# Attention's q moved ahead of RG's last unit, and the low halves of the weights kept in the pages they came in

**Trace summary.** The page is one execution under the profiler, slowest core; times in us unless marked ns, Lnnn a source line. Parts: engine busy times, 40 slices in busy tenths (PEclk is TensorE's granted clock), DMA queues, the critical chain, the costliest instruction groups (busy, mean ns, idle before and its releaser), DMA issues.

```text
span 269.1 us, 4354 instructions; the slowest of 8 cores (263.8 to 269.1 us)
## 1 busy us (share of the span) xinstructions
PE 250.6 (93%) x1496; PEld 166.8 (62%) x1496; DVE 108.6 (40%) x173; ACT 103.0 (38%) x161; POOL 16.4 (6%) x47
## 2 busy tenths in 40 slices
PE   5399999698999999999999999999978999999983
PEld 5278876577654446689888888865543332466642
DVE  0458355997969532289522516401423000000002
ACT  1469569981440507980421167171012111100001
POOL 3003710012010000000000000000000000000000
PEclk9779999999999999999999999999999999999997
DMA  5999998993599999971999999999999999999961
GB/s 71 296 318 339 345 353 284 356 321 138 197 276 317 339 340 331 358 269 32 311 304 334 343 331 348 335 296 322 325 360 331 351 314 307 327 350 342 335 269 41
DMA packets 22773, 79.75 MB, mean 296 GB/s; under 512 B 2784, under 2 KB 3040, under 8 KB 22752
## 3 DMA queue, kind: packets, MB, share of 16 engines
q1 hardware_dynamic: 22608, 79.45, 89.4%
q10 hardware_dynamic: 144, 0.02, 0.1%
HBM read 79.20 MB, written 0.26 MB: 295 GB/s over the span
## 4 chain that ended last, share of the span: by engine, by line
PE 64%; SPq 12%; DMA 9%; ACT 6%; issue 3%; DVE 3%; POOL 1%; DVEq 0%; ACTq 0%; POOLq 0%
SPq L306 12%; PE pown L1088 11%; PE pacc L1046 7%; DMA arena<-in_wu 6%; PE pacc L1047 6%; PE pacc L1048 6%; PE pacc L1185 3%; DMA par<-in_par 3%; PE pown L1061 3%; PE pc L1227 3%; PE pacc L1088 3%; PE pside L1227 3%; PE pacc L1108 2%; PE pown L1108 2%; PE pown L1048 1%
## 5 line engine op out<-in xcount | busy, mean ns | idle before, releaser
L1046 PE MATMUL pacc<-hhi,whi 128*128 128x512 f32 x96 | 39.6, 412 | 4.9 <-DVE wlo L706 4.6
L1047 PE MATMUL pacc<-hlo,whi 128*128 128x512 f32 x96 | 38.6, 402 | 0.0
L1048 PE MATMUL pacc<-hhi,wlo 128*128 128x512 f32 x96 | 38.4, 400 | 0.0
L1088 PE MATMUL pown<-arena 128*64 128x512 f32 x128 | 28.6, 596 | 0.3 <-ACT arena L656 0.3
L1108 PE MATMUL pacc<-arena 128*64 128x256 f32 x160 | 24.2, 381 | 0.9 <-DMA arena<-in_wu 0.8
L1046 PEld LDWEIGHTS pacc<-hhi,whi 128*128 128x128 f32 x96 | 18.7, 195 | 9.9 <-issue 6.1
L695 DVE TENSOR_TENSOR wlo<-arena,whi 128x1024 fp32r<-128x1024 f32 x15 | 18.2, 1218 | 16.3 <-ACT whi L434 16.3
L1088 PE MATMUL pown<-arena,hown 128*64 128x512 f32 x96 | 23.4, 600 | 0.0
L1007 DVE TENSOR_TENSOR arena<-pacc,gains 128x256 f32<-128x256 f32 x1 | 0.4, 423 | 55.7 <-ACT arena L650 55.7
L434 ACT ACTIVATE whi<-arena 128x1024 fp32r<-128x1024 f32 x15 | 15.6, 1054 | 17.0 <-PE pacc L1048 14.2
L1048 PEld LDWEIGHTS pacc<-hhi,wlo 128*128 128x128 f32 x96 | 18.7, 195 | 4.2
(11 more groups left out here) (269 smaller groups left out, 368.1 us busy)
## 6 DMA issues: line engine op xcount, KB each, us to landing
arena<-in_wu SPq DMA_DIRECT2D x139, 512.0 KB, 15.6
arena<-in_xs SPq DMA_DIRECT2D x4, 512.0 KB, 15.9
arena<-in_xt SPq DMA_DIRECT2D x3, 512.0 KB, 11.1
arena<-in_xt SPq DMA_DIRECT2D x2, 256.0 KB, 7.5
arena<-in_wu SPq DMA_DIRECT2D x2, 256.0 KB, 7.7
arena<-in_rgw SPq DMA_DIRECT2D x1, 512.0 KB, 16.9
gains<-in_gains SPq DMA_DIRECT2D x1, 512.0 KB, 17.1
x_tok<-in_xo SPq DMA_DIRECT2D x1, 256.0 KB, 16.4
```

What stands on the lines that cost most here:

```text
L1046: mm(bank, left[0], right[0], start=(k == 0), stop=False)
L1047: mm(bank, left[0], right[1], start=False, stop=False)
L1048: last = mm(bank, left[1], right[0], start=False, stop=(k == KT - 1))
L1088: last = mm(bank[OWN * half:OWN * half + OWN], tile, raw_tile(U)[:, 512 * half:512 * half + 512], start=(k == 0), stop=(k == n_k - 1))
```

**Timings so far.**

| what | before |
|---|---|
| time, median of 3 runs | 271.09 us |
| the profiled execution: its time, and the span of its slowest core | 270.76 us, 269.1 us |
| spans of the 8 cores | 263.8 to 269.1 us |
| TensorE busy | 250.6 us, 93% |
| VectorE, ScalarE busy | 108.6 us, 103.0 us |
| HBM read | 79.20 MB, 295 GB/s over the span |
| a weight unit of 512 KB, from issue to landing (median) | 15.6 us |

**Task.**

```python
h = rms_norm(x, g[0])
proj = h @ w_in                       # 1024 x (8 * 512 + 3 * 1024)
(rg_x, sb_q, sb_k, sb_v, hg_q, hg_f, hg_i, hg_g, gate_a, gate_b, gate_c) = split(proj)
y_a = rg_lru(causal_depthwise_conv(rg_x, conv_w, conv_b), ...)   # a_t, mult*i*x, scan over tokens
y_b = stick_breaking_attention(sb_q, sb_k, sb_v)                 # 8 heads of 64, causal
y_c = hgrn2_branch(hg_q, hg_f, hg_i, hg_g, lb, norm_gain)        # 4 heads, 128 x 128 state
merged = (sigmoid(gate_a) * (y_a @ w_branch[0]) + sigmoid(gate_b) * (y_b @ w_branch[1])
          + sigmoid(gate_c) * (y_c @ w_branch[2]))
x = x + rms_norm(merged @ w_out, g[1])
h2 = rms_norm(x, g[2])
x = x + rms_norm(square(relu(h2 @ w_up)) @ w_down, g[3])
```

**Modification.** The change does four things. Attention's q (an own tile) is computed ahead of RG's last full unit, and its weights are loaded in that order. HGRN's q is turned in the middle of RG's third unit instead of its second; levels 2 to 6, the recurrence's products and the key scores stand a place later in TensorE's list, and ScalarE copies attention's q earlier. The ring of low halves is gone: a low half is written over the unit's own page, which is free once the matmuls have read it, and the ring's four pages join the pages that weights land in; the table of places uses other estimates of when a page is free. On VectorE the four reads of the score sums stand between the recurrence's products, each one place earlier, the last ahead of the scans.

```diff
--- before.py
+++ after.py
@@ -32,8 +32,8 @@
 
 
 
-PLAN = ([("full", 5, range(4)), ("full", 0, range(1)), ("own", 4, range(4)), ("full", 0, range(1, 4)),
-         ("own", 1, range(4)), ("own", 7, range(4))]
+PLAN = ([("full", 5, range(4)), ("full", 0, range(1)), ("own", 4, range(4)), ("full", 0, range(1, 3)),
+         ("own", 1, range(4)), ("full", 0, range(3, 4)), ("own", 7, range(4))]
         + [("gate", (b, part), range(4)) for b in range(3) for part in range(2)]
         + [("val", 6, range(4)), ("full", 2, range(4)), ("full", 3, range(4))]
         + [("br", b, range(4)) for b in (0, 2, 1)]
@@ -42,6 +42,9 @@
 K_ORDER = (0, 4, 1, 5, 2, 6, 3, 7)
 W_RG, W_SQ, W_SK, W_SV, W_HQ, W_F, W_I, W_G = range(8)
 
+
+PACE = {"full": 5.7, "own": 1.1, "gate": 1.3, "val": 0.9, "br": 1.0, "out": 1.2, "up": 0.95, "dn": 0.9}
+SUMS = 14.0
 UNITS = {}
 STEP = []
 FULL_UNITS = []
@@ -50,9 +53,8 @@
     UNITS.setdefault((_kind, _what), _first)
     if _kind == "full":
         FULL_UNITS += range(_first, _first + len(_units))
-
-    _start = (STEP[-1] if STEP else 0) + (18 if _kind == "val" else 0)
-    STEP += [_start + (_u + 1) * (6 if _kind == "full" else 1) for _u in range(len(_units))]
+    _start = (STEP[-1] if STEP else 9.0) + (SUMS if _kind == "val" else 0)
+    STEP += [_start + (_u + 1) * PACE[_kind] for _u in range(len(_units))]
 NU = len(STEP)
 FULL_INDEX = {_u: _i for _i, _u in enumerate(FULL_UNITS)}
 U_K, U_V = (UNITS["full", w] for w in (W_SK, W_SV))
@@ -68,39 +70,37 @@
 
 
 N_PAGES = 46
-PG_HHI, PG_HLO, PG_WHI, PG_WLO = 0, 4, 8, 12
+PG_HHI, PG_HLO, PG_WHI = 0, 4, 8
 PG_XIN, PG_HGF, PG_RGXC, PG_HGB, PG_SBK, PG_SUMS, PG_SC = 16, 16, 16, 18, 18, 18, 19
 PG_XTOK, PG_FT, PG_GI, PG_SBV, PG_HID = 20, 24, 24, 24, 24
 PG_HGK, PG_STICK, PG_RGX, PG_RGU, PG_RGA, PG_RGW = 26, 26, 28, 30, 32, 34
 _LAST = STEP[-1] + 1
-OPEN = ([(p, -1, _LAST, None) for p in range(35, N_PAGES)]
+OPEN = ([(p, -1, _LAST, None) for p in (*range(12, 16), *range(35, N_PAGES))]
         + [(p, -1, STEP[FULL_UNITS[7]], None) for p in (28, 29)] + [(p, -1, STEP[U_GATE[0] + 3], None) for p in range(30, 34)]
-        + [(PG_HGB, STEP[U_SQ], STEP[U_K + 3], "b")]
+        + [(PG_HGB, STEP[U_G], STEP[U_K + 3], "b")]
         + [(p, STEP[U_GATE[0]], STEP[U_K + 3], "kd") for p in (26, 27)]
         + [(PG_RGW, STEP[U_GATE[4]], _LAST, "rgw")]
         + [(p, STEP[U_I], _LAST, "xtok") for p in range(20, 24)]
         + [(p, STEP[U_K + 1], _LAST, "ya") for p in (16, 17, 28, 29, 30, 31, 32, 33)]
-        + [(4 * i + u, STEP[U_V + u], _LAST, ("v", u)) for u in range(4) for i in range(4)]
+        + [(4 * i + u, STEP[U_V + u], _LAST, ("v", u)) for u in range(4) for i in range(3)]
         + [(p, STEP[U_BR[2]], _LAST, "av") for p in (26, 27)])
-
-
-def gone(U):
-
-    if U not in FULL_INDEX:
-        return STEP[U]
-    if U >= U_V:
-        return STEP[U_K + U - U_V] + 3
-    return max(STEP[U_GATE[4]] if U >= U_K else 0, 2 * U + 12)
 
 
 def landing_places():
 
     free = [[first, page, last, event, None] for page, first, last, event in OPEN]
     uses, places = {}, []
+    asked = 2.0
     for U in range(NU):
-        place = min((f for f in free if gone(U) <= f[2]), key=lambda f: (f[0], f[1]))
-        _, page, _, event, before = place
-        place[0], place[3], place[4] = gone(U), None, U
+        fits = [f for f in free if STEP[U] <= f[2]]
+
+        in_time = [f for f in fits if f[0] <= asked]
+        place = (min(in_time, key=lambda f: (f[2], f[0], f[1])) if in_time
+                 else min(fits, key=lambda f: (f[0], f[1])))
+        first, page, _, event, before = place
+
+        asked = max(asked, first) + (1.6 if U != 3 else 6.0)
+        place[0], place[3], place[4] = STEP[U], None, U
         uses[page] = uses.get(page, 0) + 1
         places.append((page, before, event, uses[page]))
     return places
@@ -135,8 +135,13 @@
         def raw_tile(U):
             return at(PLACES[U][0], 1024)
 
+        def low_tile(U):
+            return low_at[PLACES[U][0]][:]
+
         hhi, hlo = rounded("hhi", PG_HHI, [P, KT, S]), rounded("hlo", PG_HLO, [P, KT, S])
-        whi, wlo = rounded("whi", PG_WHI, [P, RING, 1024]), rounded("wlo", PG_WLO, [P, RING, 1024])
+        whi = rounded("whi", PG_WHI, [P, RING, 1024])
+
+        low_at = {page: rounded(f"low{page}", page, [P, 1024]) for page in sorted({PLACES[U][0] for U in FULL_UNITS})}
         xin, xtok = at(PG_XIN, KT, S), at(PG_XTOK, 4, D)
         hg_f, hg_b, f_t, hg_k = (at(p, 4, S) for p in (PG_HGF, PG_HGB, PG_FT, PG_HGK))
         rg_x, rg_m, rg_xc, rg_u, rg_a = (at(p, 4, S) for p in (PG_RGX, PG_RGX, PG_RGXC, PG_RGU, PG_RGA))
@@ -281,10 +286,7 @@
         def _(sp):
             def load_unit(U):
                 _, before, event, _ = PLACES[U]
-                if before in FULL_INDEX:
-
-                    sp.wait_ge(lo_dve, FULL_INDEX[before] + 1)
-                elif before is not None:
+                if before is not None:
                     sp.wait_ge(unit_used, before + 1)
                 elif event == "b":
 
@@ -528,11 +530,11 @@
 
             level_exp(1)
             level_exp(2)
+            copy_own(1, U_SQ)
             act.wait_ge(d_ready, 1)
             mark(a_.activation(f_t[:, :, 0:PREV], f_t[:, :, 0:PREV], ACT.Exp), d_exp)
             act.wait_ge(own_bk, 1)
             mark(a_.activation(qb[:], own_b, ACT.Exp), qb_exp)
-            copy_own(1, U_SQ)
             level_exp(3)
             act.wait_ge(unit_used, U_G + 4)
             mark(a_.activation(yc_tok[:], pown[:, 0, 0:256], ACT.Tanh, scale=half_rstd), g_tanh)
@@ -692,8 +694,8 @@
 
             def split_lo(F):
                 dve.wait_ge(hi_act, F + 1)
-                mark(v.tensor_tensor(wlo[:, F % RING], raw_tile(FULL_UNITS[F]), whi[:, F % RING].bitcast(F32),
-                                     ALU.subtract), lo_dve)
+                U = FULL_UNITS[F]
+                mark(v.tensor_tensor(low_tile(U), raw_tile(U), whi[:, F % RING].bitcast(F32), ALU.subtract), lo_dve)
 
             dve.wait_ge(par_in, 16)
             for k in range(KT):
@@ -703,7 +705,7 @@
                 if k < 2:
                     c = slice(512 * k, 512 * k + 512)
                     dve.wait_ge(*((hi_act, 1) if k else (hi_first, 1)))
-                    mark(v.tensor_tensor(wlo[:, 0, c], raw_tile(0)[:, c], whi[:, 0, c].bitcast(F32), ALU.subtract),
+                    mark(v.tensor_tensor(low_tile(0)[:, c], raw_tile(0)[:, c], whi[:, 0, c].bitcast(F32), ALU.subtract),
                          lo_dve if k else lo_first)
                 elif k % 2 == 0:
                     split_lo(k // 2)
@@ -889,6 +891,7 @@
                                  rstd_all[:, 0:2].unsqueeze(2).to_broadcast((P, 2, 256)), ALU.mult))
             mark(v.tensor_scalar(sc[OWN:P, 3], attn_t[OWN:P, :], rstd_all[OWN:P, 3:4], None, ALU.mult), sc_dve)
             recurrence_input(3)
+            gsum_part(0)
             dve.wait_ge(rg_act, 9)
             step(v.scalar_tensor_tensor(rg_m, rg_xc, 1.0, rg_m, ALU.add, ALU.mult))
             after()
@@ -896,18 +899,16 @@
             starts = [b.rearrange("p j (c n) -> p j c n", n=OWN)[:, :, :, 0] for b in (rg_a, rg_m)]
             step(v.tensor_tensor(starts[0], starts[0], first[:, 0:1].to_broadcast((P, 4, S // OWN)), ALU.mult))
             mark(v.tensor_tensor(starts[1], starts[1], first[:, 1:2].to_broadcast((P, 4, S // OWN)), ALU.max), rg_mult2)
-            gsum_part(0)
+            gsum_part(1)
             split_lo(8)
-            gsum_part(1)
+            gsum_part(2)
             dve.wait_ge(rg_mult, 1)
             step(v.tensor_tensor(rg_u, rg_u, rg_m, ALU.mult))
-            gsum_part(2)
             split_lo(9)
+            gsum_part(3)
             dve.wait_ge(dve_step, n["dve_step"])
             for j in range(4):
                 mark(v.tensor_tensor_scan(rg_m[:, j], rg_a[:, j], rg_u[:, j], 0.0, ALU.mult, ALU.add), rg_out)
-                if j == 1:
-                    gsum_part(3)
             split_lo(10)
             split_lo(11)
             dve.wait_ge(on_a, 1)
@@ -1033,7 +1034,7 @@
                         pe.wait_ge(*((lo_dve, 1) if kk else (lo_first, 1)))
                     if group == 0:
                         pe.wait_ge(h_lo, k + 1)
-                    w = [x[:, F % RING, 512 * kk:512 * kk + 512] for x in (whi, wlo)]
+                    w = [x[:, 512 * kk:512 * kk + 512] for x in (whi[:, F % RING], low_tile(FULL_UNITS[F]))]
                     h = [x[:, k] for x in (hhi, hlo)]
                     for j in range(4):
                         if kk == 1 and j == 2 and late:
@@ -1267,28 +1268,28 @@
             pe.wait_ge(h_lo, KT + 1)
             full_unit(1, 0)
             own_tile(0, U_HQ)
-            full_unit(1, 1, lambda: turn_q(0))
-            full_unit(1, 2)
+            full_unit(1, 1)
+            full_unit(1, 2, lambda: turn_q(0))
+            own_tile(1, U_SQ)
             level(0)
             full_unit(1, 3)
             level(1)
-            own_tile(1, U_SQ)
-            level(2)
```

(17 more changed lines are left out.)

**Predicted.** TensorE was taken to set the pace nearly everywhere after the first 62 us, with weight transfers tying at the end. Closed holes of 2.8 plus end waits of 1.0 gave 3.8 us, from 271.1 to 267.3 us, range 265.2 to 270.6.

**Outcome.** New time over old: 0.9856, so faster.

The changed kernel takes 266.99 us (median of 4 runs, 266.41 to 267.82) against 270.92 us (4 runs, 270.69 to 271.29): the ratio is 0.9856, with a 95% interval of 0.9824 to 0.9887, so 1.4% or 3.9 us faster. The profiled execution took 266.66 us, with a span of 264.9 us on its slowest core (3), where before it was 269.1 us on core 6. In some executions the cores of one die show a lower granted clock and take up to some tens of us longer; no ratio and no median here holds them, and of such an execution only the other cores are read.

A forecast was written before the change was run, and what follows sets the result against it.

The forecast's parts named there:

- Two holes of 2.0 and 0.8 us, to be added up.: TensorE's waits for the copy of HGRN's q and for GpSimd before the first level both close, for 2.8 us.
- that it takes the pages to bring the weights forward, by 4 to 6 us, and that TensorE needs this to keep its gain: Weight transfers: four low pages given to the pool land weights 4 to 6 us earlier, enough for TensorE's 2.8 us.
- "About 1 us" of waits at the end: TensorE's waits for weights at the end, 0.18, 0.58 us and smaller ones, go away, about 1 us in all.
- A few tenths on VectorE that the earlier reads avoid: Products coming a tile later relative to the score sums may cost VectorE a few tenths; earlier reads avoid this.
- One gate tile covers the scalings; the levels stay where they are: One 3.6 us gate tile between key scores and sums covers one or two short scalings; levels keep about their time.
- The strongest way to the other side: Full units hold pages through matmuls, the queue runs dry, attention's q or a late sum stalls TensorE: 272.5 us; slower 0.12.

**Why the prediction was right, and where its reasons were not.**

Forecast: 267.3 us from 271.1, as 2.8 us of closed holes and 1.0 us of weights landing in time. Measured: 266.99 from 270.92.

**The main cause** is that TensorE, busy 93% of the span, lost its two holes, the 2.0 us ahead of the turn of HGRN's q and the 0.8 us ahead of the first level: from HGRN's own tile to k's projection every core takes 81.6 us where it took 84.5 to 85.5. That is 3.2 of the 3.5 us by which the mean span of the 8 cores fell. With the order of the engines changed and the pages left as they were, the kernel took 0.9866 (0.9776 to 0.9957) of the time before, and that stage 81.6 us on every core; with the pages changed and the order left it took 0.9952 (0.9913 to 0.9990), and the stage was as before. VectorE's earlier reads of the score sums are part of that order: with them alone put back the stage took 83.8 us on six cores and 85.4 on two.

**Two holes of 2.0 and 0.8 us, to be added up.** The sum was right: the way to the first score sum became 3.0 us shorter on the cores whose clock had not fallen there, from 66.9 to 63.9 us. It was silent on how the two moves (the turn a unit later, attention's q ahead of the level) depend on each other. With only the turn of HGRN's q put later, TensorE's wait for the first level grew from 0.8 to 3.0 us, and the kernel became slower, 1.0058 (1.0021 to 1.0095). With the turn early and attention's q ahead of the level, the wait of 2.0 us stayed and that of 0.8 went, and the way to the first score sum took 66.1 us; its one usable time, 270.31 us, shows no gain by itself. The level is ready when ScalarE, VectorE and GpSimd have come that far, and the 3.7 us of attention's q are what fills the time until then; only with them does the late turn save anything.

**The step that failed: that it takes the pages to bring the weights forward, by 4 to 6 us, and that TensorE needs this to keep its gain.** The weights did land earlier: they kept TensorE waiting at 262 us on the slowest core before, and after the change the transfers end about 255 us. Counted from HGRN's own tile the last weights land 4.5 us earlier, in the mean of the 8 cores. But with the order of the engines changed and the pages as before it was 4.5 us too, and with the pages alone only 2.0. With the order alone the time from the first down matmul to the last norm's sum was 29.3 us on seven cores of eight, as with the whole change. The stretch of 6.4 us at 62 us in which the transfers stood at a share of 0.20 to 0.54 was filled by either alone (0.98 to 1.07 by the order, 0.93 to 1.02 by the pages). What the pages added to the order is a smaller stall at 110 to 124 us (share 0.73 to 0.93 against 0.39 to 0.63), which TensorE doesn't wait for. Alone they gave 0.5%: the waits for the last weights on the cores that started last. On top of the order no gain is measurable (0.9856 against 0.9866, with intervals of 0.3% and 0.9% to either side; mean spans 262.7 against 262.9 us).

Nor does what the transfers gain in one stretch reach the end whole. On the slowest core the transfers lost 12 us before in the three stretches at 62, 110.5 and 124.5 us and about 3 after, but from 150 to 165 us the share fell from 1.00 to 0.86, 2 us. There the queue waits up to 14.1 us for a matmul of the value projection, 6.2 before: as I read it, the queue is further ahead and must wait longer for the same point of TensorE's list.

Why the order filled the first stretch I only argue: attention's q gives its four pages back at 61 us instead of 72, and the queue issues in order, so what blocked behind them moves. It isn't the turn of HGRN's q: with that alone put later the stretch stayed (0.26 to 0.51). No run separates the earlier tile from the new list of loads.

**"About 1 us" of waits at the end.** In the down projection the three cores that started last lost 1.5 to 1.8 us before and none after, a mean of 0.6 over all cores. The term was the right one for the slowest core, and a little small. Part of it was given back elsewhere: six cores ran the first matmuls of the up projection at half clock, where four did before, for 0.3 us in the mean.

**The total fits better than its terms, and that is luck.** The measured gain of 3.9 us has an interval of 3.1 to 4.8. In the profiled executions the slowest core is another one before than after, and its 4.2 us less are a start 1.0 us earlier, 3.1 us up to k's projection and 1.8 us in the down projection, less 1.7 us of half clock in the up projection. The prediction had neither the first of these nor the last.

**A few tenths on VectorE that the earlier reads avoid.** This term was mis-sized. With these four reads in their old places TensorE waits 1.9 us ahead of the third score sum, and the kernel takes 0.9941 of the time before instead of 0.9856. The trace of before had it. On the slowest core the first read (VectorE) ended at 115.9 us and the third sum (TensorE) began at 117.4:

```profile
115.25 0.68 DVE L881 TENSOR_TENSOR arena<-pc,par 128x512 f32<-128x512 f32 x1
117.42 3.62 PE L1227 MATMUL pc<-arena 128*128 128x256 f32 x16
```

So there were 1.5 us to spare, and the sums were to come about 3 us sooner against an unmoved recurrence.

**One gate tile covers the scalings; the levels stay where they are.** Right. On core 0 key scores begin 56.6 us after HGRN's own tile before and 57.1 after, and TensorE shows no wait for the scalings.

**The strongest way to the other side** was that full units hold their pages through their matmuls and the queue runs dry. The queue does wait for such matmuls now, up to 12.6 us at a time on the slowest core, but its share from 20 to 62 us is 0.96 as before, and TensorE waits for no weight.

**What to carry to other kernels.**

A hole is closed only if the work put into it is long enough to reach the moment at which the chain of the other engines is ready: find that moment first, since a wait that is only moved comes back at the next point where the engines meet. When one engine's list is shortened ahead of a chain that stays, work out for each read between them how much it was early; here, with 1.5 us of slack against 3 us of shift, four small reads left in their places would have cost 2.2 us of the 3.2 gained up to k's projection. And when transfers are held back by pages that the busy engine frees, they come forward with that engine; more pages are only worth what is still waited for then.

**What the runs showed of the hardware.**

TensorE's clock fell after short holes, and not on every core. Before the change, on core 1, the 2.1 us wait for the copy of HGRN's q (until 48.4 us) was followed by matmuls at a granted clock of 0.50, that is 1.2 GHz. The third number from the end is that clock:

```profile
50.00:52.00 2.00, 2.00 (x6) 1.52 (x6) 1.56 (x4) 1.91 (x3) 0.00 (x0) 0.50 1.01 375
52.00:54.00 2.00, 2.00 (x10) 1.62 (x9) 1.90 (x2) 2.00 (x4) 0.00 (x0) 0.94 1.07 317
```

On core 6 the same wait left it at 1.00. Where the clock fell there, the way from HGRN's own tile to k's projection took 0.9 us more (85.4 and 85.5 us on two cores against 84.5 to 84.7); after the hole of 3.0 us that the turn put later made by itself, it fell on six cores of eight, for 1.5 to 2.9 us more. So what a hole of 2 to 3 us cost here is its length, and on some cores half as much again or nearly as much again. The same is seen behind the two norms at about 200 us, where TensorE waits 0.7, 1.4 and 0.3 us in a row. The slowest core after the change:

```profile
200.00:201.00 1.00, 1.00 (x5) 0.36 (x3) 0.00 (x0) 0.00 (x0) 0.00 (x0) 0.50 0.96 336
201.00:202.00 1.00, 1.00 (x4) 0.30 (x2) 0.00 (x0) 0.00 (x0) 0.00 (x0) 0.50 1.03 373
...
204.00:205.00 1.00, 1.00 (x8) 0.33 (x4) 0.00 (x0) 0.00 (x0) 0.00 (x0) 1.00 0.93 197
```

Core 6 before went through the same norms at 1.00 and took 30.2 us instead of 31.9 from the first up matmul to the first down matmul. In these windows of one microsecond the clock is 0.50 or 1.00 or, where it changes, between. The Trainium skill, "TensorE: Matmul & The Clock Gate", section "What's actually happening", names two states of the clock that one sees, 1.2 and 2.4 GHz; the trace agrees in these windows, with 0.50 and 1.00. Another value stands on two cores of the execution of 291.60 us (attention's q ahead of the level, the turn not moved): from 198 to 207 us their clock is 0.81 in every microsecond.
